# Four expert weight sets with the residual in DRAM, and two output projections inside the last HGRN unit

## The chip, the cores and the metric

One core of a Trainium2 chip runs one transformer block over 1024 tokens of width 1024, in float32. The time is that of one execution on the device in microseconds; the number quoted for a kernel is the median of its runs. The instruction names in the rows below are those of the engines: PE is TensorE (matrix multiply), PEld its weight loads, DVE is VectorE, ACT ScalarE, POOL GpSimd, SP SyncE, which in this kernel only issues and awaits transfers. A q behind an engine's name (SPq, ACTq) is its instruction sequencer.

## The reference

```python
h = layer_norm(x) * (1 + sc1) + sh1
mix = mixer(h)                      # HGRN recurrence (4 heads) and windowed attention, concat, @ w_out
x = layer_norm(ALPHA * x + gt1 * mix, ln1_g, ln1_b)
h = layer_norm(x) * (1 + sc2) + sh2
# router: best of 4 groups, then the best 2 of its 8 experts per token; 32 experts in all
y = silu(h[tok] @ w1[e]) * (h[tok] @ w3[e]) @ w2[e]      # for each token's two experts
x = layer_norm(ALPHA * x + gt2 * sum(weight * y), ln2_g, ln2_b)
```

An expert has three matrices of 512 x 1024 numbers, 2 MiB each in float32, so the 32 experts hold 192 MiB.

## The kernel before

The kernel is written as one instruction list per engine; the order on an engine is the order in the list, and engines meet through counting semaphores. The stages run in this order: modulation and first norm, projections and attention, the HGRN recurrence, output projection with second norm and routing, experts, final norm.

**HGRN.** The recurrence is cut into 8 units (4 heads by 2 halves of the tokens). A loop of 9 periods runs the projections of unit `period` (`z_steps`) beside the recurrence of unit `u = period - 1`. Each period has 12 steps on TensorE: after the projections of a step comes a piece of the unit, `mean_square` of the unit before (step 0), seven `gram` products (steps 1, 3, 4, 6, 8, 9, 10), `decayed_keys` (5), `state_updates` (7) and `head_product` (11). Each piece waits for VectorE and ScalarE and they wait for it. In the last period no projections are left, so TensorE has the last unit's pieces alone (lines 1367, 1376, 1385, 1398, 1401). The unit ends with `head_norm` on VectorE (L932, L934), which raises `head_out`.

**Output projection.** For each of 8 tiles of 128 tokens TensorE does 2 halves of 8 matmuls (L1498, `mix_done`), then transposes the normalised tile before (`transpose_norm`, L1222) and computes the router's logits of the one before that (`route`, L1489). VectorE takes each tile from L1060 to L1047 (residual, norm, gain, second norm; `n2_ready`), then `take_logits` (from L1009) of tile t - 2. ScalarE computes the roots, writes the normalised tile to DRAM (L653), evacuates the transposes (L660, `t2_evac`) and scales the residual `x2` in place (L662). Nine small loads of rows and router weights (`r_in`, L642 to L648) are issued by ScalarE once `head_out` counts 8 units; VectorE's first tile waits for all nine. [...]

**Experts.** The router's choice is sorted into blocks of 32 rows of one expert each. The plan (block counts per expert, order of the experts) is computed on the chip; experts 0, 1, 2 are always first, so that their weights can be loaded before the plan is known, and the rest follow in an order that `AHEAD` gives over their ranks by size. `place` p is the p-th expert in that order; it uses set `p % SETS` of the weight buffers (3 sets). SyncE's `load_expert` loads place p: it waits until w3 of the place before has landed and until the last gate/up product of place p - SETS is done (`up_done`), issues w1 and w3 (L351), waits for w1 and for the last `y_done` of place p - SETS, and issues w2 (L354). Each block costs a gather of 32 rows (POOL, L430), gate and up products (L1539), SiLU (ACT, L684), a down product (L1550) and a write of its rows to `y_d` in DRAM.

**Where the sets lie.** Sets 0 and 1 use six slots of `ring`, some of which hold `w_out` and the mixer's output until the projections are done; set 2 lies in `area`. `hx` holds the residual `x2` from the output projection to the end of the kernel. SyncE issues w1 and w3 of set 0 when the projections of the HGRN are done (`z_done`), then waits for `mix_done` of all 8 tiles, and goes on with w2 of set 0 and sets 1 and 2.

**Tail.** When the last block is written (`blocks_out`), POOL gathers each token's two rows from `y_d` (16 gathers of 512 KB), TensorE adds them with the router's weights (L1569, L1570), VectorE adds `x2` (L1183) and normalises, tile by tile, and SyncE writes the tiles out.

Of the kernel before, what the change touches and what calls it, by code (L numbers as in the profile page):

```python
# [17 lines left out]
P = 128  # L18
D = 1024
T = 1024  # L20
KD = D // P
NT = T // P
CHUNK = 64
HEADS = 4
HALF = 512
# [15 lines left out]
SETS = 3  # L41
MAX_BLOCKS = 2 * T // BLK + NE
MAX_EXPERT = T // BLK
AHEAD = [18, 20, 1, 14, 24, 4, 11, 27, 5, 21, 3, 19, 13, 7, 26, 2, 15, 10, 28, 8, 17, 0, 16, 12, 23, 9, 6, 22, 25]
# [8 lines left out]
def block_kernel(nc, x, c, w_in, b_in_row, b_in_cols, w_out, hg_lower_cols, hg_norm, attn_sinks, rel_bias,  # L53
# [5 lines left out]
    with ctx:  # L59
# [69 lines left out]
        tables0 = cut[0]  # L129
        cut[0] = 0  # L130
# [7 lines left out]
        cut[0] = tables0  # L138
        wr = part(KD * 36).rearrange("p (k n) -> p k n", k=KD)
# [10 lines left out]
        nblk, key, key_col, above, at_place, place_of, own_col, own_row, bend, bstart, first, spread = (part(NE) for _ in range(12))  # L150
# [3 lines left out]
        cut[0] = tables0  # L154
        xT, sl, hid, hidT = part(QW), part(P), part(P), part(P)
        xg, yo = [part(QW) for _ in range(2)], [part(QW) for _ in range(2)]
        g2, b2 = part(D), part(D)
# [68 lines left out]
        rows_d = nc.dram_tensor("rows_d", [2, D], f32).ap()  # L226

# [26 lines left out]
        pads_ready, rows_out = sem("pads_ready"), sem("rows_out")  # L254
        rexp_in, rexp_out, onehots, ranked, slots_ready, table_done, table_ready, plan_ready, order_ready = (sem(n) for n in (
            "rexp_in", "rexp_out", "onehots", "ranked", "slots_ready", "table_done", "table_ready", "plan_ready", "order_ready"))
        w1_in, w3_in, w2_in = ([sem(f"{n}_in{b}") for b in range(3)] for n in ("w1", "w3", "w2"))
# [7 lines left out]
        fin_rows, tail_rows, x2_scaled = sem("fin_rows"), sem("tail_rows"), sem("x2_scaled")  # L265
        last_ready = sem("last_ready")
# [13 lines left out]
        W1, W3, W2 = [slot(1), slot(3), late[0]], [slot(2), slot(4), late[1]], [slot(0), slot(5), late[2]]  # L280
# [20 lines left out]
        def _(sp):  # L301
# [56 lines left out]
            sp.wait_ge(mix_done, NT)  # L358
# [3 lines left out]
            for dst, src, arrived_in, freed in (  # L362
                    (late[0], w1, w1_in[2], ((n2_ready, NT),)),
                    (late[1], w3, w3_in[2], ((t2_done, NT), (rt_done, NT - 1), (n2_out[0], 16 * NT // 2), (n2_out[1], 16 * NT // 2)))):
                for signal, value in freed:
                    sp.wait_ge(signal, value)
                sp.dma_start(pieces(dst), src[2].rearrange("q p w -> p q w")).then_inc(arrived_in, 16)
            sp.wait_ge(rt_done, NT)
            load_down(2, slice(2, 3))
            sp.wait_ge(plan_ready, 1)  # L370
            sp.wait_ge(order_ready, 1)

# [13 lines left out]
            for p in range(NE // SETS * SETS, NE):  # L386
                load_expert(p % SETS, p, p // SETS)
# [77 lines left out]
        def _(act):  # L465
# [133 lines left out]

            act.wait_ge(y_cleared, 16 * NT)  # L600
            for period in range(UNITS + 1):
                u = period - 1
                for part3 in range(3):
                    n = 3 * period + part3
                    if 1 <= n <= 3 * UNITS:
                        gate_z(n - 1)
                    if u < 0:
                        continue
                    if part3 == 0:
                        act.wait_ge(f_ready, u + 1)  # L610
# [12 lines left out]
                        if u:  # L623
                            rms_root(u - 1)
                        for lv in (2, 3):
                            exp_level(u, lv)
                        act.wait_ge(kdt_done, u + 1)
                        nc.scalar.activation(kdT, bank(2), ACT.Copy).then_inc(kdt_evac, 1)
                    elif part3 == 1:
                        for lv in (4, 5):  # L630
                            exp_level(u, lv)
                    else:
                        act.wait_ge(ho_done, u + 1)
                        nc.scalar.activation(sq, bank(6), ACT.Square).then_inc(sq_ready, 1)
            rms_root(UNITS - 1)
# [13 lines left out]
            for t in range(NT):  # L649
                root(0)  # L650
                root(1)
                act.wait_ge(n2_ready, t + 1)
                act.dma_start(n2_d[t * P * Q4:(t + 1) * P * Q4, :].rearrange("(p q) c -> p (q c)", q=Q4), rbuf[t % 2]).then_inc(n2_out[t % 2], 16)  # L653
                if t + 2 < NT:
                    act.dma_start(xr[t % 2], x[0, (t + 2) * P:(t + 3) * P, :]).then_inc(xr_in[t % 2], 16)
# [6 lines left out]
                nc.scalar.activation(x2[:, t, :], x2[:, t, :], ACT.Copy, scale=ALPHA).then_inc(x2_scaled, 1)  # L662

# [13 lines left out]
            for dst, src in ((g2, ln2_g), (b2, ln2_b)):  # L677
                act.dma_start(dst, src.broadcast_to([P, D])).then_inc(tail_rows, 16)
# [22 lines left out]
        def _(dve):  # L701
# [351 lines left out]
            for t in range(NT):  # L1053
                dve.wait_ge(mix_done, t + 1)
# [5 lines left out]
                V.tensor_tensor(r, bank(2 * (t % 2), 2), gt1, ALU.mult).then_inc(mix_read, 1)  # L1060
# [115 lines left out]
            dve.wait_ge(x2_scaled, NT)  # L1176
# [38 lines left out]
        def _(pe):  # L1215
# [220 lines left out]

            for name in ("hf", "hq", "hg"):
                arrived(pe, name)
            for period in range(UNITS + 1):
                u = period - 1  # L1440
                for part3 in range(3):
                    z = Z0 + 3 * period + part3
                    if period < UNITS:
                        z_free(z)
                        st = view(("hf", "hq", "hg")[part3])[:, :, (period // 2) * P:(period // 2 + 1) * P]
                    for quarter in range(4):
# [4 lines left out]
                        step = 4 * part3 + quarter  # L1451
                        if step == 0 and u:
# [18 lines left out]
            pe.wait_ge(head_out, UNITS)  # L1471
            pe.wait_ge(o_evac, 16)
            arrived(pe, "wo0")
            pe.wait_ge(piece_in[3], 16 * 8)
            wo = [slot(s).rearrange("p (m n) -> p m n", m=4) for s in (0, 3)]

# [16 lines left out]
            for t in range(NT):  # L1493
                if t >= 2:
                    pe.wait_ge(mix_read, t - 1)
                for half in range(2):
# [3 lines left out]
                    if half == 0 and t >= 2:  # L1500
                        route(t - 2)
                last.then_inc(mix_done, 1)
                if t:
                    transpose_norm(t - 1)
# [53 lines left out]
            for b in range(NE % SETS):  # L1558
                expert(NE // SETS, b)
# [76 lines left out]
```

## Time and profile before

| | us |
|---|---|
| median of 3 runs (1445.12 to 1447.82) | 1447.72 |
| the profiled execution's own time | 1448.12 |
| its span, first to last instruction | 1446.2 |
| TensorE busy | 1193.1 (83%) |
| VectorE busy | 635.8 (44%) |
| ScalarE busy | 234.5 (16%) |

The profiled execution lies 0.4 us above the median. The profile counts time from the first instruction of the program; a row of a timeline gives start, duration, engine, line, operation and tiles, and in brackets how long the engine had been idle and whose result ended that. The chain of waits is the chain of work that ended last, followed back from the last instruction.
### The profile page before, as it was taken

What the parts mean: (1) busy time and instruction counts of PE and PEld (TensorE: products, weight loads), DVE (VectorE), ACT (ScalarE), POOL (GpSimd) and SP (SyncE); (2) the same over time, 40 slices, a digit from 0 to 9 for tenths busy, and PEclk for the clock granted to TensorE, in tenths of its full rate; (3) what the DMA queues carried; (4) which work ended last, traced back from release to release, by engine and by line L of the source; (5) the groups of instructions that cost most, each with busy time, mean ns of one, the idle gap of its engine ahead of it and who ended that gap; (6) DMA issues with size and microseconds to landing.
All of it is one profiled execution on the core that took longest, in us unless ns stands there. A gap on an engine that the chain in (4) does not pass through costs nothing.

```text
span 1446.2 us, 35790 instructions
## 1 busy us (share of the span) xinstructions
PE 1193.1 (83%) x15274; PEld 789.6 (55%) x15275; DVE 635.8 (44%) x1555; ACT 234.5 (16%) x467; POOL 134.7 (9%) x207
## 2 busy tenths in 40 slices
PE   5899999989999997899956888877766867887663
PEld 2435455535555555545535767755654755675431
DVE  4656466615566666268883222211121211222137
ACT  1200033223444444011110000000000000000012
POOL 0000100000000000000001111111110111111144
PEclk9998999989999998699967999988997988999967
DMA  9856500030000004311185897999999999979963
GB/s 324 300 191 232 211 23 0 1 116 0 1 1 1 0 25 151 106 59 59 58 321 182 327 373 285 368 343 372 366 341 354 371 343 368 367 278 358 358 235 131
DMA packets 99017, 300.09 MB, mean 208 GB/s; under 512 B 8778, under 2 KB 20202, under 8 KB 98844
## 3 DMA queue, kind: packets, MB, share of 16 engines
q1 hardware_dynamic: 72784, 250.62, 46.1%
q10 hardware_dynamic: 18428, 23.69, 4.8%
q0 software_dynamic: 7760, 25.18, 4.7%
q8 instruction: 29, 0.48, 0.1%
q14 instruction: 16, 0.13, 0.0%
HBM read 275.33 MB, written 24.13 MB: 207 GB/s over the span
## 4 chain that ended last, share of the span: by engine, by line
PE 52%; DMA 32%; DVE 9%; ACT 2%; issue 2%; SPq 1%; ACTq 1%; POOL 0%; DVEq 0%; POOLq 0%
DMA ring<-in_w 20%; PE ps L1291 13%; DMA area<-in_w 10%; PE ps L1498 8%; PE ps L1539 6%; PE ps L1423 4%; PE ps L1550 4%; PE ps L1367 3%; PE ps L1257 2%; PE ps L1318 2%; PE ps L1344 1%; PE ps L1426 1%; PE ps L1401 1%; DMA ring<-in_ada_w 1%; PE ps L1489 1%
## 5 line engine op out<-in xcount | busy, mean ns | idle before, releaser
L1291 PE MATMUL ps<-hx,ring 128*128 128x512 f32 x544 | 261.7, 621 | 5.0 <-DVE hx L821 4.2
L1539 PE MATMUL ps<-ring,area 128*32 128x128 f32 x6400 | 198.4, 283 | 36.6 <-DMA ring<-in_w 30.0
L1539 PEld LDWEIGHTS ps<-ring,area 128*32 128x32 f32 x6400 | 187.0, 115 | 52.4 <-DMA ring<-in_w 30.9
L1550 PE MATMUL ps<-ring,area 128*32 128x256 f32 x1600 | 108.6, 417 | 65.2 <-DVE area L1161 35.9
L1291 PEld LDWEIGHTS ps<-hx,ring 128*128 128x128 f32 x544 | 101.1, 197 | 108.6 <-issue 107.7
L1159 DVE TENSOR_TENSOR area<-area,ps 128x64 f32<-128x64 f32 x156 | 31.4, 201 | 282.0 <-PE ps L1539 278.2
L1166 DVE TENSOR_TENSOR area<-ps,area 128x256 f32<-128x256 f32 x78 | 33.1, 424 | 198.3 <-PE ps L1550 141.2
L1498 PE MATMUL ps<-ring 128*128 128x512 f32 x256 | 115.7, 608 | 2.9 <-DVE ring L934 2.9
L684 ACT ACTIVATE area<-ps 128x128 f32<-128x128 f32 x78 | 21.6, 277 | 590.2 <-PE ps L1539 543.5
L1550 PEld LDWEIGHTS ps<-ring,area 128*32 128x32 f32 x1600 | 60.2, 118 | 101.0 <-issue 85.7
L1539 PE MATMUL ps<-area 128*32 128x128 f32 x3584 | 109.7, 281 | 6.5 <-DMA area<-in_w 6.4
L1539 PEld LDWEIGHTS ps<-area 128*32 128x32 f32 x3584 | 104.7, 114 | 13.3 <-DMA area<-in_w 8.4
L1550 PE MATMUL ps<-area 128*32 128x256 f32 x896 | 61.9, 419 | 40.5 <-DVE area L1161 20.3
L1367 PEld LDWEIGHTS ps<-area 128*128 128x128 f32 x448 | 62.4, 208 | 44.8 <-DVE area L889 24.8
L430 POOL DMA_INDIRECT area<-n_d,pick x80 | 77.5, 969 | 60.5 <-POOL pick L446 59.9
L1498 PEld LDWEIGHTS ps<-ring 128*128 128x128 f32 x256 | 48.8, 195 | 61.4 <-issue 56.9
L1367 PE MATMUL ps<-area 128*128 128x64 f32 (+1 forms) x448 | 64.5, 292 | 14.2 <-DVE area L889 11.0
L1550 PEld LDWEIGHTS ps<-area 128*32 128x32 f32 x896 | 33.9, 118 | 60.7 <-issue 52.2
L1423 PE MATMUL ps<-ring,hx 128*128 128x512 f32 x128 | 60.6, 617 | 0.0
L439 POOL COPY pick<-slot_tok 128x2 int32<-128x2 int32 x1 | 0.2, 185 | 601.0 <-DVE slot_tok L1130 601.0
L446 POOL COPY pick<-slot_tok 128x1 int32 x78 | 14.2, 182 | 442.5 <-DVE area L1163 439.6
L1257 PE MATMUL ps<-ring,area 128*128 128x512 f32 x64 | 32.8, 671 | 16.5 <-DMA ring<-in_ada_w 16.5
(262 smaller groups left out, 1329.0 us busy)
## 6 DMA issues: line engine op xcount, KB each, us to landing
ring<-in_w SPq DMA_DIRECT2D x66, 2048.0 KB, 13.2
area<-in_w SPq DMA_DIRECT2D x30, 2048.0 KB, 13.5
ring<-in_ada_w SPq DMA_DIRECT2D x12, 2048.0 KB, 10.1
ring<-in_w_in SPq DMA_DIRECT2D x5, 2048.0 KB, 9.0
y_d<-area ACTq DMA_DIRECT2D x78, 128.0 KB
y_d<-area POOLq DMA_DIRECT2D x8, 512.0 KB, 13.3
area<-in_x ACTq DMA_DIRECT2D x8, 512.0 KB, 4.0
n_d<-area ACTq DMA_DIRECT2D x8, 512.0 KB, 2.9
```

Source lines behind the costliest of these rows:

```text
L430: nc.gpsimd.indirect_dma_start(out=xg[s], out_offset=None, in_=n2_d, in_offset=bass.IndirectOffsetOnAxis(ap=pick[:, s:s + 1], axis=0)).the ...
L684: nc.scalar.activation(sl, bank(2)[:, 0:P], ACT.Silu).then_inc(silu_out, 1)
L1159: V.tensor_tensor(hid[:, f], sl[:, f], bank(3)[:, f], ALU.mult).then_inc(hid_ready, 1)
L1166: V.tensor_tensor(yo[s], bank(6)[:, 0:QW], gt2, ALU.mult).then_inc(y_scaled, 1)
L1257: last = M(bank(2 + n % 2), lhsT=cond_wide[:, k, :], rhs=view(f"ada{n}")[:, k, :], start=(k == 0), stop=(k == KD - 1))
L1291: last = M(bank(z % 2), lhsT=stationary[:, k], rhs=hT[:, k, half * HALF:(half + 1) * HALF], start=(k == 0), stop=(k == KD - 1))
L1318: last = M(bank(2, 2)[:, j * 256 + lo:j * 256 + BAND], lhsT=mixT[base:base + DH, 4 + j, i * P:(i + 1) * P], rhs=kT[base:base + DH, i * P - ...
L1367: last = M(bank(4 + s % 2)[:, i * n:(i + 1) * n], lhsT=a[:, i * P:(i + 1) * P], rhs=rhs, start=True, stop=True)
L1423: M(bank(i % 2), lhsT=hT[:, k, i * P:(i + 1) * P], rhs=view("hi")[:, k, :], start=(k == 0), stop=(k == KD - 1))
L1498: last = M(bank(2 * (t % 2) + half), lhsT=mixT[:, m, t * P:(t + 1) * P], rhs=wo[m // 4][:, m % 4, half * HALF:(half + 1) * HALF], start=(m ...
L1539: last = M(o[g * BLK:(g + 1) * BLK, 0:P], lhsT=xT[:, k * BLK:(k + 1) * BLK], rhs=W[:, k, g * P:(g + 1) * P], start=(k == 0), stop=(k == KD ...
L1550: last = M(bank(6)[q * BLK:(q + 1) * BLK, 0:QW], lhsT=hidT[:, k * BLK:(k + 1) * BLK], rhs=w2v[:, k, q * QW:(q + 1) * QW], start=(k == 0), ...
```

## The change

Two edits are made at once.

1. `EARLY = 2`: the 32 matmuls of output tiles 0 and 1 are spread over the steps of the last unit (`EARLY_AT` matmuls ahead of each step's piece). The first waits until ScalarE and VectorE have read the last two projections. ScalarE copies the products into `x2` (`take_early`, four copies), and VectorE reads them from there. Tiles 2 to 7 follow after the unit, tiles 2 and 3 without waiting for its `head_out`. The transposes and router products get another order: those of tile 0 after tile 3, of tiles 1 to 5 inside and behind the later tiles, and the product of tile 5 stands between the two halves of tile 7. ScalarE evacuates a tile's transposes two tiles later (`evac_norm`).
2. `SETS = 4`: W1 and W3 of set 2 lie in `hx`, the others of sets 2 and 3 in `late`. The scaled residual is written to DRAM (`x2_d`, eight writes of 512 KB by ScalarE) and read back by SyncE after the last weights; VectorE's first tile of the tail waits for all eight (`x2_back`). The rows `ln2_g` and `ln2_b` move from ScalarE to SyncE, ahead of that. Experts 0 to 3 are first, `AHEAD` is another order, and 32 places are 8 whole turns. Small working tiles move.

```diff
-SETS = 3
+SETS = 4
+EARLY = 2
-        W1, W3, W2 = [slot(1), slot(3), late[0]], [slot(2), slot(4), late[1]], [slot(0), slot(5), late[2]]
+        W1 = [slot(1), slot(3), hx[:, 0:SLOT], late[1]]
+        W3 = [slot(2), slot(4), hx[:, SLOT:2 * SLOT], late[2]]
+        W2 = [slot(0), slot(5), late[0], late[3]]
@@ sync
             load_gate_up(0, slice(0, 1))
-            sp.wait_ge(mix_done, NT)
+            sp.wait_ge(mix_done, NT - EARLY)
             load_down(0, slice(0, 1))
             load_gate_up(1, slice(1, 2))
             load_down(1, slice(1, 2))
+            sp.wait_ge(n2_ready, NT)
+            load_down(2, slice(2, 3))
+            sp.wait_ge(t2_done, NT)
+            sp.wait_ge(rt_done, NT - 1)
...
+            sp.dma_start(pieces(W1[3]), w1[3].rearrange("q p w -> p q w")).then_inc(w1_in[3], 16)
             sp.wait_ge(rt_done, NT)
+            sp.dma_start(pieces(W3[3]), w3[3].rearrange("q p w -> p q w")).then_inc(w3_in[3], 16)
+            sp.wait_ge(x2_out, 16 * NT)
+            load_gate_up(2, slice(2, 3))
+            sp.wait_ge(table_done, 1)
             sp.wait_ge(plan_ready, 1)
             sp.wait_ge(order_ready, 1)
+            load_down(3, slice(3, 4))
...
+            done = sp.value_load(bendi[0:1, NE - 3:NE - 2], min_val=1, max_val=MAX_BLOCKS)
+            sp.wait_ge(y_done, done)
+            for dst, src in ((g2, ln2_g), (b2, ln2_b)):
+                sp.dma_start(dst, src.broadcast_to([P, D])).then_inc(tail_rows, 16)
+            done = sp.value_load(bendi[0:1, NE - 2:NE - 1], min_val=1, max_val=MAX_BLOCKS)
+            sp.wait_ge(up_done, done)
+            for t in range(NT):
+                sp.dma_start(x2[:, t, :], x2_d[t * P:(t + 1) * P, :]).then_inc(x2_back, 16)
@@ scalar
+            def take_early(t):
+                for half in range(2):
+                    act.wait_ge(early_done, 2 * t + half + 1)
+                    nc.scalar.activation(x2[:, t, half * HALF:(half + 1) * HALF], bank(half), ACT.Copy).then_inc(early_out, 1)
...
+                act.wait_ge(x2_scaled, t + 1)
+                act.dma_start(x2_d[t * P:(t + 1) * P, :], x2[:, t, :]).then_inc(x2_out, 16)
+            for t in range(NT):
+                if t >= 2:
+                    evac_norm(t - 2)
+                if t == NT - 1:
+                    evac_norm(t - 1)
+                root(0)
+                root(1)
+                act.wait_ge(n2_ready, t + 1)
...
+            evac_norm(NT - 1)
@@ vector
-            dve.wait_ge(x2_scaled, NT)
+            dve.wait_ge(x2_back, 16 * NT)
@@ tensor
+            EARLY_M = (4, 5, 6, 7, 0, 1, 2)
+            EARLY_AT = (3, 3, 3, 3, 2, 2, 0, 3, 3, 3, 3, 4)
+            def mix_step(t, half, m):
+                if m == EARLY_M[0] and t:
+                    pe.wait_ge(early_out, 2 * (t - 1) + half + 1)
+                if m == 3:
+                    pe.wait_ge(head_out, UNITS - 1)
...
+                    if period == UNITS and part3 == 0:
+                        arrived(pe, "wo0")
+                        pe.wait_ge(piece_in[3], 16 * 8)
+                        z_free(Z_ALL)
+                        z_free(Z_ALL + 1)
...
+                        if period == UNITS:
+                            for _ in range(EARLY_AT[step]):
+                                t, half, m = next(early_steps)
+                                mix_step(t, half, m)
...
+            pe.wait_ge(early_out, 2 * EARLY)
+            for t in range(EARLY, NT):
+                if t >= EARLY + 2:
                     pe.wait_ge(mix_read, t - 1)
+                if t == NT // 2:
+                    pe.wait_ge(head_out, UNITS)
                 for half in range(2):
...
+                    if half == 0:
+                        if t == 4:
+                            route(0)
+                            transpose_norm(1)
+                        if t == 6:
+                            route(3)
+                            transpose_norm(4)
+                        if t == 7:
+                            route(5)
                 last.then_inc(mix_done, 1)
+                if t == 3:
+                    transpose_norm(0)
+                if t == 4:
+                    route(1)
+                    transpose_norm(2)
+                if t == 5:
+                    route(2)
+                    transpose_norm(3)
+                if t == 6:
+                    route(4)
+                    transpose_norm(5)
+            transpose_norm(NT - 2)
```

## Rows read from the trace of the kernel before

**Rows 1.** The page's first line.

```profile
span 1446.2 us, 35790 instructions
```

**Rows 2.** Table of stretches: PE, PEld, DVE, ACT, POOL busy; PEclk, DMA share, GB/s.

```profile
565.10:595.20 30.10, 21.71 (x100) 19.95 (x100) 19.97 (x49) 7.44 (x14) 0.00 (x0) 0.52 0.20 82
730.20:771.00 40.80, 15.51 (x182) 13.91 (x180) 32.86 (x123) 6.66 (x13) 1.22 (x2) 0.58 0.96 377
771.10:792.90 21.80, 15.90 (x448) 14.10 (x448) 3.68 (x14) 0.83 (x3) 4.43 (x7) 0.85 0.29 91
814.20:818.10 3.90, 3.67 (x132) 3.40 (x124) 0.52 (x2) 0.28 (x1) 0.81 (x1) 1.00 0.27 87
900.40:905.00 4.60, 4.33 (x144) 3.89 (x136) 0.56 (x2) 0.28 (x1) 0.96 (x1) 1.00 0.25 82
919.60:1246.40 326.80, 239.23 (x6184) 196.58 (x6180) 60.00 (x229) 10.82 (x39) 44.68 (x77) 0.89 0.95 360
1273.20:1279.50 6.30, 5.43 (x160) 4.72 (x160) 1.57 (x7) 0.28 (x1) 1.15 (x2) 1.00 0.20 66
```

**Rows 3.** Timeline of SyncE: issues of weights, start and time to issue.

```profile
730.18 0.37 SPq L354 DMA_DIRECT2D ring<-in_w  x1
...
792.94 0.95 SPq L351 DMA_DIRECT2D ring<-in_w  x2
...
818.15 1.30 SPq L351 DMA_DIRECT2D ring<-in_w  x2
...
838.39 0.93 SPq L351 DMA_DIRECT2D area<-in_w  x2
...
919.62 0.92 SPq L351 DMA_DIRECT2D ring<-in_w  x2
...
1246.45 0.92 SPq L351 DMA_DIRECT2D area<-in_w  x2
```

**Rows 4.** The chain of waits: a half's two by eight records, and the last weights.

```profile
714.63 6.87 PE ps L1498 x16
...
1366.22 12.53 DMA ring<-in_w
```

**Rows 5.** Timeline of TensorE: last two units, first projections, first block.

```profile
540.71 1.00 PE L1367 MATMUL ps<-area 128*128 128x64 f32 x8
...
571.35 1.97 PE L1367 MATMUL ps<-area 128*128 128x64 f32 x8 [3.25 <-DVE area L889]
...
594.21 0.95 PE L1401 MATMUL ps<-area 128*128 128x64 f32 x4
...
600.93 30.80 PE L1498 MATMUL ps<-ring 128*128 128x512 f32 x64 [2.95 <-DVE ring L934]
...
774.99 5.05 PE L1539 MATMUL ps<-ring,area 128*32 128x128 f32 x128 [6.06 <-DVE area L1152]
```

**Rows 6.** Timeline of VectorE: last unit, first tile, tiles 6 and 7.

```profile
564.37 0.75 DVE L913 SCALAR_TENSOR_TENSOR ring<-ps,small,ring 128x512 f32<-128x512 f32 x1 [6.29 <-ACT ring L494]
...
600.12 0.75 DVE L934 SCALAR_TENSOR_TENSOR ring<-ring,small,area 128x512 f32<-128x512 f32 x1
...
618.21 1.22 DVE L1060 TENSOR_TENSOR area<-ps,area 128x1024 f32<-128x1024 f32 x1 [17.22 <-PE ps L1498]
...
713.85 1.22 DVE L1060 TENSOR_TENSOR area<-ps,area 128x1024 f32<-128x1024 f32 x1 [0.63 <-PE ps L1498]
...
724.81 1.28 DVE L1047 SCALAR_TENSOR_TENSOR area<-area,small 128x1024 f32<-128x1024 f32 x1
...
730.25 1.22 DVE L1060 TENSOR_TENSOR area<-ps,area 128x1024 f32<-128x1024 f32 x1 [0.63 <-PE ps L1498]
```

**Rows 7.** Timeline of ScalarE's sequencer: the last of the nine row loads.

```profile
614.38 0.45 ACTq L648 DMA_DIRECT2D area<-in_b_sub  x1
```

**Rows 8.** Timeline of the tail: first gather, first addition on VectorE.

```profile
1386.81 0.98 POOL L455 DMA_INDIRECT ring<-y_d,sloti  x1 [22.53 <-DVE small L1172]
...
1400.04 1.22 DVE L1183 TENSOR_TENSOR ring<-ps,hx 128x1024 f32<-128x1024 f32 x1 [10.32 <-PE ps L1570]
```

More of the change, by code:

```diff
@@ L129, in block_kernel @@
         tables0 = cut[0]
+        late.append(part(SLOT))
+        work0 = cut[0]
         cut[0] = 0
@@ L138, in block_kernel @@
         cut[0] = tables0
+        nblk, key, key_col, above, at_place, place_of, own_col, own_row, bend, bstart, first, spread = (part(NE) for _ in range(12))
         wr = part(KD * 36).rearrange("p (k n) -> p k n", k=KD)
@@ L149, in block_kernel @@
         blk_oh = part(2 * NT * MAX_BLOCKS).rearrange("p (n j) -> p n j", j=MAX_BLOCKS)
-        nblk, key, key_col, above, at_place, place_of, own_col, own_row, bend, bstart, first, spread = (part(NE) for _ in range(12))
         gt2 = area[:, 17792 - QW:17792]
         assert cut[0] <= 17792 - QW
-        cut[0] = tables0
-        xT, sl, hid, hidT = part(QW), part(P), part(P), part(P)
+        cut[0] = work0
+        hidT = part(P)
         xg, yo = [part(QW) for _ in range(2)], [part(QW) for _ in range(2)]
-        g2, b2 = part(D), part(D)
+        xT, sl, hid = keep[:].bitcast(f32), mean[:], ones[:]
+        g2, b2 = (ring[:, 4 * SLOT + i * D:4 * SLOT + (i + 1) * D] for i in range(2))
         assert cut[0] <= 17792 - QW
@@ L226, in block_kernel @@
         rows_d = nc.dram_tensor("rows_d", [2, D], f32).ap()
+        x2_d = nc.dram_tensor("x2_d", [T, D], f32).ap()
         piece_in = [sem(f"piece_in{s}") for s in range(5)]
@@ L629, in _ @@
                     elif part3 == 1:
-                        for lv in (4, 5):
-                            exp_level(u, lv)
+                        exp_level(u, 4)
+                        if period == UNITS:
+                            take_early(0)
+                        exp_level(u, 5)
                     else:
@@ L634, in _ @@
                         nc.scalar.activation(sq, bank(6), ACT.Square).then_inc(sq_ready, 1)
+                        if period == UNITS:
+                            take_early(1)
             rms_root(UNITS - 1)
@@ L648, in _, with evac_norm @@
             act.dma_start(br[:, NG:36], b_sub.broadcast_to([P, NE])).then_inc(r_in, 16)
[L649 to L655, printed above, removed]
+            def evac_norm(t):
                 act.wait_ge(t2_done, t + 1)
@@ L1053, in _ @@
             for t in range(NT):
-                dve.wait_ge(mix_done, t + 1)
+                if t < EARLY:
+                    dve.wait_ge(early_out, 2 * t + 2)
+                else:
+                    dve.wait_ge(mix_done, t - EARLY + 1)
                 dve.wait_ge(xr_in[t % 2], 16 * (t // 2 + 1))
@@ L1435, in _ @@
             pe.wait_ge(o_evac, 16)
+            wo = [slot(s).rearrange("p (m n) -> p m n", m=4) for s in (0, 3)]
+            EARLY_M = (4, 5, 6, 7, 0, 1, 2)
+            EARLY_AT = (3, 3, 3, 3, 2, 2, 0, 3, 3, 3, 3, 4)
+            early_steps = iter([(t, half, m) for t in range(EARLY) for half, m in
+                                [(0, m) for m in EARLY_M] + [(1, m) for m in EARLY_M] + [(0, 3), (1, 3)]])
+            def mix_step(t, half, m):
[3 more added lines that the diff above has]
+                    pe.wait_ge(head_out, UNITS - 1)
+                step = M(bank(half), lhsT=mixT[:, m, t * P:(t + 1) * P], rhs=wo[m // 4][:, m % 4, half * HALF:(half + 1) * HALF],
+                         start=(m == EARLY_M[0]), stop=(m == 3))
+                if m == 3:
+                    step.then_inc(early_done, 1)
             for name in ("hf", "hq", "hg"):
@@ L1468, in _ @@
             mean_square(UNITS - 1)
[L1471 to L1475, printed above, removed]
             def transpose_norm(t):
@@ L1557, in _ @@
                     expert(i, b)
-            for b in range(NE % SETS):
-                expert(NE // SETS, b)
             for t in range(NT):
```

31 lines of the change are left out of this document (11 added, 20 removed).

## The prediction

> **What bounds the kernel now.** I read the table of stretches first, then SyncE's timeline, then the timelines of the last HGRN unit and the projections, then the tail. Three regimes matter, and each has another limit.
>
> In the expert stage the weights' stream is the limit, with holes. From the first load behind the projections (730.18) to the landing of the last one (1366.22 + 12.53 = 1378.75) pass 648.6 us [rows 3, 4]; 94 of the 96 loads of 2 MiB lie there, only w1 and w3 of expert 0 come before. In four stretches the DMA engines stand at 0.20 to 0.29: 21.8, 3.9, 4.6 and 6.3 us, 36.6 together [rows 2]. The largest is the time from the last preload to the third block's `up_done`; the others are also waits for a set. Between 919.6 and 1246.4 the share is 0.95 [rows 2].
>
> In the last unit TensorE is busy 21.71 of 30.10 us, but at a clock of 0.52 [rows 2]: the engine had gaps there, and a gram product takes 1.97 us where it took 1.00 a unit earlier [rows 5].
>
> In the projections TensorE and VectorE are level: VectorE goes from tile to tile in 16.40 us (713.85 to 730.25) and idles only 0.63 of it [rows 6].
>
> **Part 1, the last unit.** A projection matmul takes 6.87 / 8 = 0.859 us at full clock [rows 4], so 32 take 27.5. They can start when VectorE has read the last projection, 564.37 + 0.75 = 565.1; the unit's last product ended at 594.21 + 0.95 = 595.16 [rows 5, 6]. With this filling TensorE should not idle, so its clock should be full, and the unit's own work shrinks from 21.7 to about 11.4 (by 1.00 against 1.97) plus 1.1 for `mean_square` of unit 6, which now stands behind the new wait; its reader on ScalarE comes later anyway. Sum 27.5 + 12.5 = 40.0; I add 2.4 for a slow restart (the first 64 records took 30.80 instead of 4 x 6.87 = 27.5, so up to 3.3 [rows 4, 5]) and 0.5 for `take_early`, behind which ScalarE's exponent of level 5 is queued. The unit ends at 608.0, 12.9 later. From there to `head_out` took 600.87 - 595.16 = 5.7 [rows 5, 6]; at full clock I take 4.8. `head_out` comes **12.0 us later**. Bounds: 10 (no losses) and 27.5 (nothing covered).
>
> **Part 2, the projections.** TensorE does six tiles instead of eight and gains 27.5 us there, but VectorE still has eight. Its first tile waits for the nine loads, of which the last is issued at 614.38 and which hang on `head_out` as before; from `head_out` to the first tile 618.21 - 600.87 = 17.3 us [rows 6, 7]. So VectorE starts at 630.2, again 12.0 later: the early tiles lie ready and cannot be used. A tile costs it 724.81 + 1.28 - 713.85 = 12.24, and the router's part 16.40 - 12.24 - 0.63 = 3.53 [rows 6]. Tile 6 is normalised after seven tiles and four router parts (0 to 3): 630.2 + 85.7 + 14.1 = 730.0. Now the new order bites: the product of tile 5 stands between the halves of tile 7, needs ScalarE's evacuation of tile 5, and that comes behind the wait for tile 6's norm. After 730.0 follow about 1.5 us on ScalarE, 2 to 3.6 of product, and half a tile, 6.87: tile 7 is ready at about 742, while VectorE would be free at 733.5. So `mix_done` counts 6 at 742, **12 us later** than 730.18 [rows 3], and VectorE takes tile 7 there instead of 730.25. What follows up to the first block (774.99 - 730.25 = 44.7 us [rows 5, 6]) stays; the first block starts at 786.9. Bound below: without the wait at tile 7 the shift is 3.5. The eight writes of the residual take ScalarE an issue each and hide behind VectorE, except the last, for which SyncE waits with w1 and w3 of set 2 queued behind; its queue is not empty by then.
>
> The Trainium skill, in "TensorE: Matmul & The Clock Gate", section "HAM oscillation — how this bites in real kernels", says that a TensorE which waits between bursts pays its slow start at each burst. The last unit's 0.52 fits that [rows 2]; by that rule tiles 4 to 7, each now waiting for VectorE, would each lose up to the 3.3 us above, of which only tile 7's lies on the path, and the time would be 3 us longer.
>
> **Part 3, the stream.** Two prices, from two rows: seven loads without blocks fill 40.8 us [rows 2], of which I put 2 on the start, so 5.5 a load. In 919.62 to 1246.45, 17 experts or 51 loads, 39 blocks ran beside them (ScalarE's count): 326.8 - 51 x 5.5 = 46.3, or 1.19 a block [rows 2, 3]. Test on before: 94 x 5.5 + 72 blocks x 1.19 (six of the 78 ran in the gaps) + 36.6 + 5 starts x 2 = 649.3 against 648.6.
>
> After: which gaps stay? Running the reference's router on its inputs gives the blocks of each expert; in the new order the places hold 3, 4, 3, 3, 2, 2, 1, 1, 8, 1, 1, 5, 2, 3, 2, 2, 1, 1, 8, 1, 3, 1, 2, 2, 1, 5, 2, 2, 2, 2, 1, 1. A block lasts (818.15 - 792.94) / 4 = 6.30 us on TensorE, and the sets came free 18.0, 43.2 and 63.4 us after the first block [rows 3, 5], now at 804.9, 830.1, 850.3 and about 869.5. The ten loads from 742 end at 742 + 2 + 55 + 4.4 (three residual writes, 1.6 MB at 360 GB/s) = 803.4; gap 1.5. Three loads and four blocks from 804.9 end at 828.2; gap 1.9. From 850 on the queue is never empty: the longest expert is 8 x 6.30 = 50.4 us and the other three sets hold some 58 us of loads. Sum: 94 x 5.5 + 76 x 1.19 + 3.4 + 3 x 2 + 4.4 = 621.2, so the last weights land at 742 + 621 = 1363, **15.5 us earlier**. The gaps give back 33, the later start takes 12, blocks that ran in gaps and the residual's writes take the rest.
>
> **Part 4, the tail.** From the last landing to the end 1446.2 - 1378.75 = 67.4 us [rows 1, 4]. Behind the last weights the queue now holds 1 MB of rows and 4.2 MB of residual, 14.5 us at 360 GB/s. VectorE's first addition came 1400.04 - 1378.75 = 21.3 us after the landing, so the residual arrives in time. But the first gather is issued 8.1 us after it [rows 8], with 6.4 us of the residual still to come. If they share evenly, the first two gathers land about 3 us later; if they queue, 6.4; nothing if the rest is faster. I take 3, the middle: tail 70.4. The Trainium skill, "DMA: Bandwidth & Descriptors", section "Queues, rings and completion order", has each DMA engine go round between its queues packet by packet, which would make it the 3 and not the 6.4.
>
> **Sum.** 1363 + 70.4 = 1433.6 of span; the execution's own 1448.12 (0.4 above the median) lies 1.9 above its span, so 1435.5; I say **1435**, 0.9% under the median.
>
> **The rivals.**
> - *TensorE stays at the low clock in the last unit.* Then a matmul costs 1.72, 32 cost 55, with 21.7 + 2 of its own the unit ends near 644, 48 later instead of 12.9: 1435 + 35 = 1470, slower. For it: 0.52 in that unit [rows 2], and its waits for VectorE remain between the pieces. Against: VectorE's part was 20.0 of 30 us there, so TensorE should now be the late one. It decides from a unit that ends after 620.8. Chance 0.12.
> - *The early matmuls find no cover*, full clock or not, the unit ends 27.5 later: 1435 + 15 = 1450. Chance 0.10.
> - *Tile 7 isn't held up*, `mix_done` shifts by 3.5: 1427. Speaks against it the plain order of waits. Chance 0.12.
> - *Four sets do not close the gaps*: the stream stops for sets elsewhere, 33 us stay: 1468. Only if the block counts come in another order. Chance 0.06.
>
> **How the numbers follow.** The forecast has 0.60. Its own range is 1425 to 1445 (part 1 from -3 to +5, prices of the stream ±5, tail -3 to +3). Taking in the cheaper front and the uncovered one gives 1422 to 1451, with the two slow cases, 0.18, left out. About 0.2%, 3 us, is what a measurement can tell from no change: faster 0.71 (forecast and cheap front), same 0.12 (uncovered matmuls and the forecast's edge), slower 0.17.
>
> **What would show it.** In the changed profile: gram products of the last unit near 1.0 us and a clock near 1.0 between 570 and 608; `head_out` near 613; VectorE's first tile near 630 without waiting for L1498; a wait of some 8 us before its last tile, released by the projections; w2 of set 0 issued near 742; no stretch over 4 us with DMA under 0.5 between 750 and 1360; the last load landing near 1363; the first addition of the tail 22 to 27 us after it. The prediction is wrong if the last unit ends after 621, or if the stream has gaps beyond 850, or if a load or a block beside it costs more than in the rows above.

## The result, and the profile of the changed kernel

The changed kernel takes 1442.66 us (median of 10 runs, 1441.12 to 1446.09) against 1446.97 for the kernel before beside it (median of 10 runs); the ratio is 0.9971, 95% interval 0.996 to 0.9981. It is faster, by about a third of what was forecast (4.3 us instead of 12.7); the time lies at the slow end of the range of 1425 to 1445 that the forecast gave itself. The profiled execution took 1442.68 us. The page's first line:

```profile
span 1440.7 us, 35798 instructions
```

The table of stretches of the changed kernel (columns as in [rows 2]): the last unit, the two holes that are left, the same dense stretch as before, and two pieces of the tail.

```profile
565.60:607.50 41.90, 41.04 (x166) 23.42 (x166) 20.07 (x48) 8.40 (x15) 0.00 (x0) 0.96 0.14 57
...
794.90:805.50 10.60, 9.52 (x300) 8.42 (x292) 2.07 (x8) 0.56 (x2) 2.12 (x3) 1.00 0.45 170
826.80:831.20 4.40, 3.69 (x132) 3.42 (x124) 0.97 (x4) 0.28 (x1) 0.82 (x1) 1.00 0.27 81
...
919.60:1246.40 326.80, 248.44 (x6851) 208.82 (x6840) 67.46 (x258) 12.19 (x44) 49.48 (x86) 0.94 0.92 349
1376.00:1378.00 2.00, 0.00 (x0) 0.00 (x0) 0.00 (x0) 0.00 (x0) 0.00 (x0) 0.50 0.49 198
1378.00:1380.00 2.00, 0.00 (x0) 0.00 (x0) 0.00 (x0) 0.00 (x0) 0.00 (x0) 0.50 0.26 104
```

Two things stand out. The last unit runs at a clock of 0.96 and TensorE is busy in 41.04 of 41.90 us, as wanted. And the dense stretch, which answers to the sixth row of [rows 2], moves less than before: 349 GB/s instead of 360, a DMA share of 0.92 instead of 0.95, although more sets were meant to keep it fuller (ScalarE counts 44 blocks in it instead of 39).

SyncE's timeline (answers to [rows 3]): first load behind the projections, the first two loads into a freed set, the last weights, the residual's eight reloads.

```profile
738.84 0.37 SPq L363 DMA_DIRECT2D ring<-in_w  x1
...
805.55 0.95 SPq L360 DMA_DIRECT2D ring<-in_w  x2
...
831.20 0.94 SPq L360 DMA_DIRECT2D ring<-in_w  x2
...
1356.40 0.37 SPq L363 DMA_DIRECT2D area<-in_w  x1
...
1359.00 7.00 SPq L407 DMA_DIRECT2D hx<-x_d  x8
```

VectorE's timeline (answers to [rows 6]): the end of `head_norm`, the first tile, tile 7 with its wait.

```profile
611.51 0.75 DVE L970 SCALAR_TENSOR_TENSOR ring<-ring,small,area 128x512 f32<-128x512 f32 x1
...
627.87 1.23 DVE L1099 TENSOR_TENSOR area<-hx,area 128x1024 f32<-128x1024 f32 x1 [15.49 <-DMA area<-in_b_sub]
...
738.90 1.23 DVE L1099 TENSOR_TENSOR area<-ps,area 128x1024 f32<-128x1024 f32 x1 [7.09 <-PE ps L1559]
```

TensorE's timeline (answers to [rows 5]; each matmul leaves two records, so x16 is a half's eight): a gram product of the last unit, the second half of tile 7, the first block.

```profile
600.38 1.00 PE L1406 MATMUL ps<-area 128*128 128x64 f32 x8
...
731.70 7.11 PE L1559 MATMUL ps<-ring 128*128 128x512 f32 x16
...
786.29 4.07 PE L1617 MATMUL ps<-ring,keep 128*32 128x128 f32 x72 [7.74 <-DVE keep L1191]
```

The tail (answers to [rows 8]): the last down product, which waits for the last weights; the last block's write; `blocks_out`; the first gather; the first addition.

```profile
1367.83 2.87 PE L1628 MATMUL ps<-area 128*32 128x256 f32 x32 [2.30 <-DMA area<-in_w]
...
1371.34 0.56 ACTq L722 DMA_DIRECT2D y_d<-area  x1
1381.68 0.06 DVE L1211 MEMSET small<- 128x1 f32 x1 [10.51 <-DMA y_d<-area]
...
1382.01 0.98 POOL L475 DMA_INDIRECT ring<-y_d,sloti  x1 [33.04 <-DVE small L1211]
...
1394.54 1.23 DVE L1222 TENSOR_TENSOR ring<-ps,hx 128x1024 f32<-128x1024 f32 x1 [9.62 <-PE ps L1646]
```

From the last write's issue to `blocks_out` pass 10.3 us; in the kernel before it was 3.5. In this time nothing else is computed. From 1376 on most DMA engines have nothing left: a share of 0.49, then 0.26, as much as 4 busy engines of 16. The DMA queues of the stretch from 1376 to 1382 (busy tenths in 40 slices, then queue, packets, MB, share) tell what those few carry: the residual's reload (q1) and the last block's rows (q10).

```profile
DMA  9997523323232323223222231223121111111000
...
q1 hardware_dynamic: 173, 0.60, 24.6%
q10 hardware_dynamic: 112, 0.11, 5.2%
```

### The profile page after: what moved, and what is told of

Read it like the earlier page. It is cut to its first block, busy times and chain, and to the rows that moved or that the text cites. A ratio compares the mean times of both kernels' runs of the same rounds, so it can differ in the third digit from the quotient of the medians.

```text
span 1440.7 us, 35798 instructions
## 1 busy us (share of the span) xinstructions
PE 1179.0 (82%) x15274; PEld 779.9 (54%) x15275; DVE 636.4 (44%) x1555; ACT 236.4 (16%) x471; POOL 134.7 (9%) x207
## 4 chain that ended last, share of the span: by engine, by line
PE 42%; DMA 36%; DVE 14%; ACT 3%; issue 2%; ACTq 1%; SPq 1%; POOL 0%; DVEq 0%; POOLq 0%
DMA ring<-in_w 16%; PE ps L1330 13%; DMA area<-in_w 9%; DMA hx<-in_w 8%; PE ps L1462 4%; PE ps L1617 3%; PE ps L1406 3%; PE ps L1487 2%; PE ps L1628 2%; PE ps L1296 2%; PE ps L1357 2%; PE ps L1383 1%; PE ps L1559 1%; PE ps L1465 1%; PE ps L1440 1%
## 5 line engine op out<-in xcount | busy, mean ns | idle before, releaser
L1617 PE MATMUL ps<-ring,keep 128*32 128x128 f32 x5248 | 160.5, 281 | 26.6 <-DMA ring<-in_w 18.3
L1617 PEld LDWEIGHTS ps<-ring,keep 128*32 128x32 f32 x5248 | 151.9, 114 | 37.9 <-DMA ring<-in_w 20.9
L1198 DVE TENSOR_TENSOR ones<-mean,ps 128x64 f32<-128x64 f32 x156 | 31.4, 201 | 223.1 <-PE ps L1617 192.2
L1559 PE MATMUL ps<-ring 128*128 128x512 f32 x192 | 88.4, 619 | 12.1 <-DVE area L1099 12.1
L1628 PEld LDWEIGHTS ps<-ring,area 128*32 128x32 f32 x1312 | 48.8, 116 | 82.5 <-issue 69.7
L1617 PE MATMUL ps<-hx,keep 128*32 128x128 f32 x2560 | 78.9, 281 | 4.9 <-DMA hx<-in_w 4.9
L1628 PEld LDWEIGHTS ps<-area 128*32 128x32 f32 x1184 | 43.3, 113 | 70.8 <-issue 58.3
L1617 PEld LDWEIGHTS ps<-hx,keep 128*32 128x32 f32 x2560 | 75.3, 114 | 9.5 <-DMA hx<-in_w 6.3
L1617 PE MATMUL ps<-area,keep 128*32 128x128 f32 x2176 | 66.7, 282 | 4.2 <-DMA area<-in_w 4.2
L1617 PEld LDWEIGHTS ps<-area,keep 128*32 128x32 f32 x2176 | 63.4, 114 | 8.4 <-DMA area<-in_w 5.5
## 6 DMA issues: line engine op xcount, KB each, us to landing
y_d<-area POOLq DMA_DIRECT2D x8, 512.0 KB, 12.9
```

Source lines behind the costliest of these rows:

```text
L1198: V.tensor_tensor(hid[:, f], sl[:, f], bank(3)[:, f], ALU.mult).then_inc(hid_ready, 1)
L1559: last = M(bank(2 * (t % 2) + half), lhsT=mixT[:, m, t * P:(t + 1) * P], rhs=wo[m // 4][:, m % 4, half * HALF:(half + 1) * HALF], start=(m ...
L1617: last = M(o[g * BLK:(g + 1) * BLK, 0:P], lhsT=xT[:, k * BLK:(k + 1) * BLK], rhs=W[:, k, g * P:(g + 1) * P], start=(k == 0), stop=(k == KD ...
L1628: last = M(bank(6)[q * BLK:(q + 1) * BLK, 0:QW], lhsT=hidT[:, k * BLK:(k + 1) * BLK], rhs=w2v[:, k, q * QW:(q + 1) * QW], start=(k == 0), ...
```

## The experiments

All times are medians; each ratio is to runs of the kernel before on the same chip. In the table the stream runs from the issue of w2 of set 0 to the last down product, which starts when the last weights land, and the tail from there to the end of the span.

| kernel | median us | ratio, 95% | w2 of set 0 | last weights | stream | tail |
|---|---|---|---|---|---|---|
| before | 1446.97 | | 730.18 | 1378.88 | 648.7 | 67.3 |
| changed | 1442.66 | 0.9971 (0.996 to 0.9981) | 738.84 | 1367.83 | 629.0 | 72.9 |
| sets_only | 1432.54 | 0.9893 (0.9872 to 0.9915) | 728.01 | 1356.51 | 628.5 | 73.9 |
| early_only | 1455.79 | 1.0056 (1.0038 to 1.0074) | 734.07 | 1383.86 | 649.8 | 67.7 |
| before_y16 | 1390.44 | 0.9607 (0.9588 to 0.9626) | 726.90 | 1321.20 | 594.3 | 67.0 |
| after_y16 | 1374.39 | 0.9492 (0.9474 to 0.9509) | 738.56 | 1301.72 | 563.2 | 69.2 |
| sets_y16 | 1362.73 | 0.9404 (0.9381 to 0.9428) | 729.45 | 1292.65 | 563.2 | 67.2 |

**The two parts alone.** sets_only sets `EARLY = 0` and keeps the projections' old order; early_only keeps `SETS = 3`.

> The kernel before with four sets and the residual in DRAM, and with the projections in their old places (EARLY = 0). By the terms of the forecast: w2 of set 0 issued near 730, stream 621, tail 70.4, in all 1424 us. By what the changed kernel's trace shows (stream 628.9, tail 73.0): 730.2 + 628.9 + 73.0 + 1.9 = 1434 us. Rival: the early projections help the sets in some way (the preload starts while more of the projections is behind it), then sets alone stay above 1438.

> The kernel before with the two projections inside the last unit and the new order of the projections, with three sets and the residual in SBUF. If the two parts add up, this kernel is later than before by what its first block is late (11.3 us in the changed kernel): 1447 + 11 = 1458 us. Rival: the shift at the front disappears in the stream's holes, as the first sets are then waited for less: under 1452 us.

Measured: 1432.54 and 1455.79, the first near the second of its two sums, the other 2 us under its own. The parts add up within the intervals (0.9893 + 0.0056 = 0.9949 against 0.9971). Four sets take 20 us off the stream and put 6.6 on the tail; the early projections leave the stream as long as it was (649.8) and cost 8 us in front of it. The executions differ by up to 5 us in when the last HGRN units begin, so this is counted from SyncE's first load of w1, issued when the HGRN's projections end, to w2 of set 0: 171.1 us before, 170.9 with the sets alone, 179.3 with the early projections alone, 179.4 with both.

**One write on four engines, or four writes on sixteen.** A block's rows lie in SBUF as four groups of 32 partitions, a quarter of the columns each.

In the cut below `rows` stands for `bass.ds(j * (2 * BLK) + s * BLK, BLK)`, the block's 32 rows.

```diff
-act.dma_start(y_d[rows, :].rearrange("r (q c) -> q r c", q=Q4), yo[s]).then_inc(y_out[s], 16)
+for q in range(Q4):
+    act.dma_start(y_d[rows, q * QW:(q + 1) * QW], yo[s][q * BLK:(q + 1) * BLK, :]).then_inc(y_out[s], 16)
```

VectorE's waits on `y_out` count 64 in place of 16.

> The changed kernel, with each block's write of its rows as four writes of 32 rows by 1 KB instead of one whose pattern in DRAM has an outer dimension of 4. Spread over 16 engines the writes take 0.37 a block, so with the gathers' 0.35 a load takes 5.5 + 0.774 x 0.72 = 6.06, the stream ends up to 49 us earlier, the last write no longer takes 10 us: 1390 us, or up to 1410 if TensorE or a set is late next. Rival: writes and reads beside the loads slow the memory as a whole, whichever engine carries them: 1440 to 1446, the three more issues a block on ScalarE costing nothing or little. By the Trainium skill, 'DMA: Bandwidth & Descriptors', section 'Why a DMA increments its semaphore by 16 and not by 1', a transfer uses the largest number of engines up to 16 that divides the slowest dimension of both of its patterns, and from ScalarE's queue the lowest-numbered of them, which would be the same four each time; that is the theory's side.

> The kernel before with the same four writes for each block. By the theory of the four engines the dense stretch falls from 6.41 to 6.06 us a load, but the stream's holes (a set that is not free) grow as the loads get quicker: 10 to 25 us faster, 1422 to 1437, less than what the changed kernel gains. Rival (memory as a whole): within 3 us of 1447.

Measured: 1374.39 and 1390.44, 68 and 57 us less. Both gained more than expected: they lie 16 us under 1390 and 32 us under 1422. The expectations had kept 5.5 us for a load, which the prices below put lower. The rival, a memory that is slowed as a whole whichever engine carries the writes, wanted 1440 or more and is out. The change itself is worth more where the writes are spread: 1390.44 to 1374.39, 16 us, and four sets alone 27.7 (1390.44 to 1362.73, on two chips; 29 by the ratios).

That leaves a doubt: is it the number of engines, or the cut in four? Two controls keep the four writes and their bytes, with the DRAM pattern's outer dimension at 4 or 8 (the rows inside a block then come out in another order, so the output is not the reference's):

```diff
-y_d[rows, q * QW:(q + 1) * QW]
+y_d[rows, q * QW:(q + 1) * QW].rearrange("(b a) c -> a b c", a=4)
```

> The changed kernel with four writes a block as in after_y16, but each with its DRAM pattern as 4 x 8 rows in place of 32 (which mixes up the rows inside a block: the output's rows are not the reference's). Same number of issues, packets and bytes, only the outer dimension is 4. Theory of the four engines: 128 packets on four engines again, so the time goes back to the changed kernel's, 1435 to 1450. Rival (the gain came from cutting the write in four, not from the engines): near 1374. By the Trainium skill, 'DMA: Bandwidth & Descriptors', section 'Why a DMA increments its semaphore by 16 and not by 1', 4 of 32 gives four engines.

> As after_4w_k4, with the pattern as 8 x 4 rows: outer dimension 8 (rows mixed up as there). Theory: 16 packets on each of eight engines, 0.74 us a block, and 5.5 + 0.774 x (0.74 + 0.35) = 6.34 a load on those: between the two, 1395 to 1412. Rival (the cut): near 1374.

Measured: 1449.76 (ratio 1.0006, 0.9993 to 1.0018) and 1418.68 (0.9799, 0.9773 to 0.9825), so 4, 8 and 16 give 1449.8, 1418.7 and 1374.4: the order that the theory wants, though 8 is 7 us outside its range, and the runs do not show why. At four engines the cut in four gains nothing: by the ratios (1.0006 against 0.9971) after_4w_k4 is 5 us slower than the changed kernel with its one write; whether that comes from the three more issues or from the other order of the rows is not shown. The same stretch of the three kernels, in that order:

```profile
919.60:1246.40 326.80, 253.63 (x7084) 215.49 (x7088) 69.97 (x267) 12.22 (x44) 51.77 (x90) 0.96 0.93 350
```

```profile
919.60:1246.40 326.80, 251.82 (x7410) 216.46 (x7405) 72.15 (x276) 12.78 (x46) 52.92 (x92) 1.00 0.97 373
```

```profile
919.60:1246.40 326.80, 276.73 (x8030) 237.50 (x8024) 79.47 (x305) 14.00 (x51) 57.53 (x100) 0.99 1.02 406
```

A share of 1.02 is what full engines read; 0.93 looked like "nearly full" and was not: for a part of the time 12 engines waited for 4. A short piece of the changed kernel's dense stretch, in the columns of [rows 2], shows it:

```profile
940.60:943.10 2.50, 1.49 (x28) 1.13 (x32) 1.14 (x5) 0.23 (x1) 0.18 (x1) 1.00 0.26 104
```

A share of 0.26 is again as much as 4 engines of 16. SyncE issues the next w2 at 942.07, when w1 has landed on the last of them, and until then the others have no weights to move. In the trace's packet records exactly four packets of all queues together are under way for 24.0 of the 326.8 us (for 11.6 in the kernel before and 0.1 in after_y16).

This is the rule of the Trainium skill, "DMA: Bandwidth & Descriptors", section "Why a DMA increments its semaphore by 16 and not by 1": a transfer runs on the largest number of engines up to 16 that divides the outermost dimension of both patterns, and from ScalarE's queue on the lowest-numbered ones. The three runs agree with the number; that it is the same four each time fits their being the late ones for 500 us, and is not seen directly, as the records do not name the engine.

The DMA queues of the same stretch give the prices. First the kernel before, then the changed one, then after_y16 (weights on q1, blocks' rows on q10, gathers on q0):

```profile
q1 hardware_dynamic: 27103, 107.67, 86.9%
q10 hardware_dynamic: 5110, 5.08, 4.4%
q0 software_dynamic: 1824, 4.98, 4.1%
```

```profile
q1 hardware_dynamic: 25806, 102.48, 82.8%
q10 hardware_dynamic: 5841, 5.80, 5.0%
q0 software_dynamic: 2112, 5.77, 4.7%
```

```profile
q1 hardware_dynamic: 30045, 119.33, 90.4%
q10 hardware_dynamic: 9628, 6.60, 6.3%
q0 software_dynamic: 2443, 6.69, 5.6%
```

after_y16 moves 119.33 / 2.097 = 56.9 loads there: 0.904 x 326.8 / 56.9 = 5.19 us a load on each engine. The changed kernel writes 44 blocks: 0.050 x 326.8 x 16 / 44 = 5.94 us of engine time a write, 1.49 on each of four, and a gather 0.047 x 326.8 / 44 = 0.35 on each of sixteen. With 48.9 loads (102.48 / 2.097) the four engines are busy 48.9 x 5.19 + 44 x 1.84 = 334.8 us, a share of 1.02; in the kernel before 51.3 x 5.19 + 39 x 1.82 = 337.2, or 1.03. These are estimates, with the load's price taken from after_y16; by them the four were full in both kernels.

**Fastest version.** Four sets, old projections, spread writes:

> Four sets without the early projections, and with the four writes over 16 engines. If the early part costs here what it costs with one write (1442.7 - 1432.5 = 10 us): 1374.4 - 10 = 1364 us, the fastest of all. Rival: with the loads quicker the start of the stream matters less, as sets are waited for between 800 and 850 in any case: 1370 or more.

Measured: 1362.73, as expected, 6.0% under the kernel before on its chip (ratio 0.9404). Its table of stretches shows what is left, holes from 790 on (6.4, 3.8 and 2.6 us idle), as quicker loads wait for sets again:

```profile
790.00:800.00 10.00, 8.79 (x253) 7.55 (x257) 2.76 (x11) 0.28 (x1) 2.30 (x4) 1.00 0.36 119
...
810.00:820.00 10.00, 9.13 (x285) 8.12 (x280) 1.99 (x7) 0.28 (x1) 2.17 (x4) 1.00 0.62 239
820.00:830.00 10.00, 7.36 (x209) 5.79 (x204) 2.71 (x11) 0.56 (x2) 1.60 (x4) 1.00 0.74 271
```

**The wait at tile 7.**

```diff
-                        if t == 7:
-                            route(5)
                 last.then_inc(mix_done, 1)
+                if t == 7:
+                    route(5)
```

> The changed kernel with the router product of tile 5 behind the second half of tile 7 instead of between its halves. The forecast's step says that this product, which waits for ScalarE behind the norm of tile 6, holds up tile 7; in the changed kernel VectorE waited 7.09 us for it. Without it w2 of set 0 is issued some 5 to 7 us earlier and the first block too: 1436 to 1438 us. Rival: tile 7 is held by another wait (the bank that VectorE's tile 5 frees, or ScalarE's root) and VectorE starts it at the same time: 1441 to 1443.

Measured: 1438.69, ratio 0.9939 (0.9924 to 0.9954), just above the 1436 to 1438 expected. VectorE's timeline of after_nr5, tile 7:

```profile
731.65 1.22 DVE L1099 TENSOR_TENSOR area<-ps,area 128x1024 f32<-128x1024 f32 x1 [3.85 <-PE ps L1559]
```

The wait falls from 7.09 to 3.85, so the product between the halves is about half of it. The rest is TensorE's order: tile 7 starts behind tile 4's product, which waits 6.0 us for ScalarE. That wait costs twice: behind it the granted clock was 0.50 (710.58 to 715.75), and product, transposes and tile 7's two halves took 3.63, 1.95 and 15.81 us; at full clock a product, the transposes and tile 5's two halves of the changed kernel took 1.98, 1.12 and 13.90. The 4.4 us between them, an estimate, are more than the wait that is left.

**The loads ahead of VectorE's first tile.** SyncE issues the four loads of router weights beside ScalarE's others, also behind `head_out`.

> The changed kernel with the four loads of the router's weights issued by SyncE (which waits there for mix_done anyway) in place of ScalarE, all still behind head_out. In the changed kernel the last of ScalarE's eleven issues ends at 625.3, 13 us after head_out, 8.0 of it for two of these four, and VectorE's first tile starts at 627.87. The forecast's step says that this is what holds VectorE, the early tiles lying ready: the first tile then comes 5 to 6 us earlier, every later tile and the first block as well, 1437 us. Rival: VectorE gains nothing for the end, as tile 7 waits for TensorE (7.09 us before 738.90) and the stream for its four engines: 1441 to 1443.

Measured: 1442.95, ratio 0.9973 (0.9958 to 0.9988), no gain. VectorE's timeline:

```profile
622.75 1.22 DVE L1100 TENSOR_TENSOR area<-hx,area 128x1024 f32<-128x1024 f32 x1 [13.81 <-DMA area<-in_b_sub]
```

The wait is 13.81 instead of 15.49. The last load was issued 4.1 us after `head_out` instead of 12.6, but landed 9.7 us after its issue instead of 2.9: nearly all of the wait is the transfers themselves (3.84 MB with the first two tiles of x), not ScalarE's issues. My expectation took the issues for the cause; that VectorE waits for these loads stands.

**The residual's reload.** Tiles 2 to 7 are read back after `blocks_out`, on a semaphore of their own, for which VectorE waits at tile 2.

```diff
             for t in range(NT):
+                if t == 2:
+                    sp.wait_ge(blocks_out, 1)
-                sp.dma_start(x2[:, t, :], x2_d[t * P:(t + 1) * P, :]).then_inc(x2_back, 16)
+                sp.dma_start(x2[:, t, :], x2_d[t * P:(t + 1) * P, :]).then_inc(x2_back if t < 2 else x2_rest, 16)
```

> The changed kernel with the residual's tiles 2 to 7 read back only when the last block's rows are written (tiles 0 and 1 as before, and VectorE waits for the rest at tile 2). The forecast put the reload's price in the tail at 3 us, from the gathers' sharing. The changed kernel's trace shows another place: the last write of a block took 10.12 us instead of 3.29, as it waits among the reload on its four engines. If that is the price, the last write falls to 4 to 6 us and the end comes 4 to 6 us earlier: 1437 to 1439. Rival: the gathers and the late reload now share, so that the first tiles come as late as before: 1441 to 1444.

Measured: 1438.57, ratio 0.994 (0.9925 to 0.9956). The tail of after_late:

```profile
1370.47 0.56 ACTq L724 DMA_DIRECT2D y_d<-area  x1
1373.93 0.06 DVE L1213 MEMSET small<- 128x1 f32 x1 [3.63 <-DMA y_d<-area]
...
1384.60 2.08 PE L1649 MATMUL ps<-ring,area 128*128 128x512 f32 x2 [14.78 <-DMA ring<-y_d,sloti]
...
1390.35 1.23 DVE L1226 TENSOR_TENSOR ring<-ps,hx 128x1024 f32<-128x1024 f32 x1 [13.17 <-PE ps L1650]
```

The write takes 3.5 us again, 6.9 less. But the gathers now share with the reload, and the first addition comes 16.4 us after `blocks_out` instead of 12.9: both theories are half right, and the tail shrinks by 2.6 (1436.5 - 1366.18 = 70.3).

Put together with the spread writes, and with the router's loads issued by SyncE, it gains nothing:

> Four sets, projections in their old places, four writes over 16 engines, the four small router loads issued by SyncE, and the late reload: what helped put together. In sets_y16 the last write took 6.2 us behind the reload; with the late one 4, the small loads some 2 us: 1358 to 1360 us against 1362.7. Rival: nothing left to gain in the tail with 16 engines, 1362 to 1364.

Measured: 1362.51, ratio 0.9423 (0.9399 to 0.9447). With sixteen engines the last write took 6.3 us behind the reload and takes 3.0 without it, but the first addition now comes 17.8 us after `blocks_out` instead of 12.1: the shared gathers take that back, and more.

## Why the prediction missed

The sign held, the early projections cost time and the sets saved more, as forecast; the gain was a third of the forecast. By its steps, in the profiled execution:

| term | forecast | measured |
|---|---|---|
| end of the last unit's products | 608.0 | 607.5 |
| `head_out` | 612.9 | 612.3 |
| VectorE's first tile | 630.2 | 627.9 |
| w2 of set 0 | 742 | 738.8 |
| first block | 786.9 | 786.3 |
| stream | 621 | 629.0 |
| tail | 70.4 | 72.9 |

**Part 1 held.** The 32 matmuls filled the unit at full clock (gram products 1.00 us). The rival of the low clock, and that of uncovered matmuls, are out.

**Part 2 held, a little too dear.** VectorE began when the nine loads had landed, with the early tiles ready and useless, and the wait at tile 7 was 7.09 us against 8. So this part costs time: 8 us alone (early_only). TensorE's 27.5 us saved bought nothing, since VectorE's eight tiles set the pace and now start later. Of the halves behind a wait, tile 4's first took 9.7 us instead of 7 after a wait of 12, and VectorE waited only 0.49 us for the router's product behind it; tile 7's first took 8.94, hidden behind ScalarE's evacuation of tile 5; tile 7's second took 7.11. This is the slow start after a wait that the Trainium skill tells of in "TensorE: Matmul & The Clock Gate", section "HAM oscillation — how this bites in real kernels"; here it cost the path little, and tiles 5 and 6 did not show it. From tile 7 to the first block passed 47.4 us instead of 44.7, which ate most of the 3 us that I had put too much on the front.

**Part 3 is the step that failed: "Two prices, from two rows", 5.5 us a load and 1.19 a block.** The sets came free as told, the first three at 805.55, 831.20 and 850.85 against 804.9, 830.1 and 850.3, and behind them the stream paused for a set only briefly (a share of 0.78 from 866 to 872). The holes in front of the first two were longer than the 1.5 and 1.9 us of the forecast (the rows above have 10.6 us at a share of 0.45 and 4.4 at 0.27), so the sign "no stretch over 4 us with DMA under 0.5" failed. That cost nothing at the end, as the sets' times did not move: the start 3.2 us earlier than forecast only made the first hole longer. So up to 850 the forecast was 0.6 us out, and what is missing lies in the dense stream: from 850.85 to 1367.83 it took 517.0 us, where the forecast had 1363 - 850.3 = 512.7. The prices were wrong in opposite directions. I took the load's from a stretch in which a normalised tile and some rows go through ScalarE's queue too (0.66 MB), left the rest to the blocks, and read a DMA share of 0.95 as the limit of sixteen engines. Spread over the engines that set the pace, a load is 5.19 / 1.02 = 5.09 us and a block 1.84 / 1.02 = 1.80. The packet records agree on the load: most of its 4 KB packets last 159 ns, and 32 of them, one engine's share, are 5.09 us. The two pairs of prices part where the mix is another. In the changed kernel's dense row (48.9 loads, 44 blocks) the old pair gives 321.3 us, the new one 328.1, measured 326.8. From 850.85 on (78 loads, 68 blocks by ScalarE's count) the old pair gives 509.9, the new one 519.4, measured 517.0. The new pair is an estimate too: in the dense row of the kernel before it gives 331 for 326.8. The check on the kernel before could not show it: its dense row is the one that the block's price was taken from.

So nothing in the changed kernel slows the stream; a block had this price before as well. But it caps what more sets can bring, and the runs with spread writes show how much: four sets alone are worth 14 to 16 us with the writes on four engines and 27.7 with sixteen. The forecast's terms made it 24 (27.4 of stream less 3 of tail).

**Part 4 missed the place.** I put 3 us on gathers that share with the residual. They didn't meet it: the last block's write did, on its four engines, 10.3 us instead of 3.5. The price was 5.6 (72.9 against 67.3), inside the 0 to 6.4 that I had kept open. With 0.6 to 850, 4 behind it and 2.5 here the 7.1 us between the span and its forecast (1440.7 against 1433.6) are accounted for; the rest of the missing gain is the median of before, 0.75 lower in the runs beside it, and the 0.4 by which its profiled execution lay above. That a DMA engine goes round between its queues packet by packet, by the Trainium skill's "DMA: Bandwidth & Descriptors", section "Queues, rings and completion order", fits the write's slow passage (44 packets of q1 and 44 of q10 between 1378 and 1380), but it worked on a transfer that I had costed at nothing. after_late shows both costs, one in place of the other.

Of the rivals, "tile 7 is not held up" and "four sets do not close the gaps" are out by the rows above. What the forecast named as its own undoing, a load or a block beside it that costs more than in its rows, is what came.

## What to carry to other kernels

Look at the outermost dimension of every transfer that runs beside a stream: with 4 there, it loads a quarter of the engines, and a mean DMA share of 0.93 can mean a few full engines and not many nearly full ones; short pieces of the stretch, here one at 0.26, tell the two apart. Two prices that are fitted to two stretches want a third with another mix to test them; a check on the stretch that they came from shows nothing. Work moved off one engine gains nothing while another paces the stage, and costs what it delays there.

## What the hardware showed that I had not expected

The size of the effect: 10 MB (78 blocks of 128 KB) of the 308 MB that the changed kernel moves, written through four engines, cost 68 us of 1443. What counts is how many engines carry them and not in how many writes they are cut: four writes on four engines took no less time than one. Full engines carry 406 GB/s here, against 349 to 360 in the stretch that I had taken for saturated.
